# An encoder layer on one core: POOL scales the rows for the output projection from the fourth tile on, and one top-k round is moved

## The chip, the core and the metric

The kernel runs on one core of a Trainium2 chip. The metric is the device time of one execution in microseconds, as the median of several executions. The engines are PE (matrix products and transposes), DVE (elementwise work and searches), ACT (activations and copies), POOL (elementwise work and indirect DMA) and SP (which issues the plain DMAs). Each engine works through its own list of instructions in order and waits for others by semaphores.

## The reference

A prompt of 1024 tokens and a sample of 512 tokens, both 1024 wide, pass one layer. What matters here:

```
h     = rms_norm(x)
A     = attention(h)            # 512 columns
C     = conv_group(h)           # 512 columns
mixed = concat(rms_norm(A) * attn_out_g, rms_norm(C) * conv_out_g)
x1    = x + mixed @ w_out
h2    = rms_norm(x1) * ffn_norm_g
aff   = softmax(h2 @ w_router)              # 16 experts
gate, idx = top_k(aff per expert, 128 of the prompt, 64 of the sample)
y     = x1 + sum over experts of gate * swiglu_expert(h2[idx])
```

## The kernel before

The 1536 tokens are 12 tiles of 128 rows, counted here from 0: tiles 0 to 7 are the prompt, 8 to 11 the sample. The kernel has stages: input projection with the convolution beside it, attention, output projection with residual, norm and router, the choice of tokens, and then 16 experts. The change lies in the output projection, and the choice of the prompt's tokens is partly laid beside it.

For each tile the output projection goes as follows.

- `mix_rows(t)` (DVE, line 1092) fills the one buffer `mix` (128 rows by 1024 columns): each half of the columns is multiplied by its row's reciprocal norm (`cst`) and by a gain (`rowp`) in one instruction with two tensor inputs. It waits on `mT >= t`, that is, until PE has transposed tile t-1 out of `mix`. Each of the two instructions counts `m_ok` up.
- `mixed_transposes(t)` (PE, line 1512) waits for both halves and transposes them. ACT copies the high part, `mix_high` (line 732), and DVE takes the low part, `mix_low` (line 1097).
- `out_half(t, 0)` and `out_half(t, 1)` (PE, lines 1337 to 1339) make the product with `w_out` in three passes. The first half waits until the residual of tile t-1 has read the same PSUM banks (`x1_ok >= t`).
- `residual(t)` (DVE, line 1106) adds x; ACT squares the sum; `ffn_norm(t)` (DVE, lines 1110 to 1114) makes `h2`; PE transposes it (line 1534) and multiplies it with the router (line 1540).

PE's order in pass t of the loop is: transposes of tile t+1, first half of tile t, transposes of `h2` of tile t-1, second half of tile t, router of tile t-1. One exception: the transposes of tile 2 (`EARLY`) come at the end of pass 1, not at its start. DVE's order in pass t is: residual and norm of tile t-1, low part of tile t+1, rows of tile t+2. So the rows of tile 3 stand in DVE's pass 1, behind the low part of tile 2.

From pass 9 on (line 1207 and after), DVE also has the prompt's top-k: 128 values are found in 16 rounds, each with a search of 8 maxima, of their places, and a replacement (lines 1150 to 1153). The table says how many rounds stand at the end of which pass; what remains comes after the last tile.

```
ROUNDS_BESIDE = {ROT_TILES + 1: 3, ROT_TILES + 2: 4, ROT_TILES + 3: 5}
```

After the last round DVE needs the router's result for tile 11 (line 1125), and then works out the chosen rows; POOL gathers them from memory, and the first expert starts. POOL has no work between the input projection and this gather.

Of the kernel before, what the change touches and what calls it, by code (L numbers as in the profile page):

```python
# [29 lines left out]
ALU = mybir.AluOpType  # L30
# [7 lines left out]
TILES = (N_PROMPT + N_SAMPLE) // P  # L38
HD = 64
NH, NKV = 8, 2  # L40
AW = NH * HD
# [4 lines left out]
ROT_TILES = N_PROMPT // P  # L46
# [15 lines left out]

SELECT = [(0, ROT_TILES, HALF, CAP_P), (ROT_TILES, TILES, N_SAMPLE // 2, CAP_S)]
SEL_ROWS = 2 * NE
ROUNDS_BESIDE = {ROT_TILES + 1: 3, ROT_TILES + 2: 4, ROT_TILES + 3: 5}


COL_TAP, COL_BIAS = 0, NC_CONV * CONV_K
# [12 lines left out]
EARLY = 2  # L81


CV, C_STD, C_RSTD, M_SSQ, M_MS, M_STD, M_RSTD = 0, 1, 2, 3, 5, 7, 9
# [4 lines left out]
def encoder_layer_kernel(nc, x_prompt, x_sample, w_in, w_out, w_router, w_gate, w_up, w_down,  # L89
# [18 lines left out]
    with ExitStack() as ctx:  # L108
        def sem(name):
            return ctx.enter_context(nc.semaphore(name))  # L110
# [10 lines left out]
        tok = in_region(ctx, "tok", [P, TILES, AW], F32)  # L121
# [116 lines left out]
        lngb_in = sem("lngb_in"); cT = sem("cT"); c_bn = sem("c_bn"); c_var = sem("c_var"); c_cen = sem("c_cen"); a_sq = sem("a_sq")  # L238
        c_std = sem("c_std"); c_rstd = sem("c_rstd"); c_ln = sem("c_ln"); c_act = sem("c_act"); c_sq = sem("c_sq")
        m_var = sem("m_var"); m_std = sem("m_std")  # L240
        m_rstd = sem("m_rstd"); m_ok = sem("m_ok"); mT = sem("mT"); mT_h = sem("mT_h"); mT_l = sem("mT_l"); proj = sem("proj")
        xr_in = [sem(f"xr_in{i}") for i in range(2)]
        x1_ok = sem("x1_ok"); f_sq = sem("f_sq"); f_var = sem("f_var"); f_std = sem("f_std"); f_rstd = sem("f_rstd"); h2_ok = sem("h2_ok")
        y_out = [sem(f"y_out{i}") for i in range(2)]; h_out = [sem(f"h_out{i}") for i in range(2)]
# [238 lines left out]
        @block.gpsimd  # L483
        def _(pool):
            pool.memset(stat[:, 0, 4:5], 1.0).then_inc(root_one, 1)
            for c0, c1 in ((0, PAD), (PAD + N_PROMPT, N_PROMPT + 3 * PAD), (SLOT - PAD, SLOT)):
                pool.memset(conv[:, 1:, c0:c1], 0.0).then_inc(pads_zero, 1)


            pool.wait_ge(tables_in, 32)  # L490
            for x in range(2):
                for which, dst in ((0, rot_c), (1, rot_s)):
                    gain = rope_gain[:, (2 * x + which) * HD:(2 * x + which + 1) * HD]
                    pool.tensor_tensor(dst[:, x, :, :], rot_src[:, which, :, :],
                                       gain.unsqueeze(1).broadcast_to([P, ROT_TILES, HD]), ALU.mult).then_inc(rot_ready, 1)
            pool.wait_ge(rot_ready, 4)

            for tab in (rot_c, rot_s):
                pool.tensor_scalar(tab[:, 0, :, :], tab[:, 0, :, :], float(HD) ** -0.5, None, ALU.mult).then_inc(rot_ready, 1)
            pool.wait_ge(rot_ready, 6)  # L500

            for n, (g, c, t) in enumerate(TOK_STEPS):
                heads = 4 if c < 2 else NKV
                w, r, x = heads * HD, t - GROUPS[g][0], (0 if c < 2 else 1)

                def by_head(table):
                    return table[:, x, r, :].unsqueeze(1).broadcast_to([P, heads, HD])

                s_pairs = by_head(rot_s).rearrange("p h (d two) -> p h d two", two=2)
                src = qn[:, n % 2, 0:w].rearrange("p (h d) -> p h d", h=heads)  # L510
                pair = qn[:, n % 2, 0:w].rearrange("p (h d two) -> p h d two", h=heads, two=2)
                turn = q_turn[:, 0:w].rearrange("p (h d two) -> p h d two", h=heads, two=2)
                dst = tok[:, t, c * CCOLS:(c + 1) * CCOLS] if c < 2 else k_tok[:, t, :]
                pool.wait_ge(t_norm, n + 1)
                if n >= 1:
                    pool.wait_ge(rope_c, n)
                pool.tensor_tensor(turn[:, :, :, 0], pair[:, :, :, 1], s_pairs[:, :, :, 0], ALU.mult)
                pool.tensor_tensor(turn[:, :, :, 1], pair[:, :, :, 0], s_pairs[:, :, :, 1], ALU.mult).then_inc(rope_a, 1)
                pool.wait_ge(rope_a, n + 1)
                pool.tensor_tensor(src, src, by_head(rot_c), ALU.mult).then_inc(rope_b, 1)  # L520
                pool.wait_ge(rope_b, n + 1)
                pool.tensor_tensor(dst, qn[:, n % 2, 0:w], q_turn[:, 0:w], ALU.add).then_inc(rope_c, 1)

            pool.wait_ge(prompt_rows, 1)
            prompt_h_stored(pool)
            pool.sem_inc(dma_turn, 1)
            pool.indirect_dma_start(xg_p[:, :], None, h_rows, bass.IndirectOffsetOnAxis(ap=rows_p[:, 0:1], axis=0)
                                    ).then_inc(gathered, 16)
            pool.wait_ge(sample_rows, 2)
            y_stored(pool)  # L530
            pool.sem_inc(dma_turn, 1)
            pool.indirect_dma_start(xg_s[:, :], None, h_rows, bass.IndirectOffsetOnAxis(ap=rows_sg[:, 0:1], axis=0)
                                    ).then_inc(gathered_s, 16)
            pool.tensor_copy(cur_sg[:, :], rows_sg[:, 0:1]).then_inc(asked, 1)
            pool.wait_ge(asked, 1)
            pool.wait_ge(sample_rows, 3)

            def gather(e):

                pool.tensor_copy(cur_p[:, :], rows_p[:, bass.ds(e, 1)]).then_inc(cur_ok, 1)  # L540
                pool.wait_ge(cur_ok, e)
                pool.sem_inc(dma_turn, 1)
                pool.indirect_dma_start(xg_p[:, :], None, h_rows, bass.IndirectOffsetOnAxis(ap=cur_p[:, :], axis=0)
                                        ).then_inc(gathered, 16)

            def gather_pair(i):

                pool.tensor_copy(cur_sg[:, :], rows_sg[:, bass.ds(i, 1)]).then_inc(cur_s_ok, 1)
                pool.wait_ge(cur_s_ok, i)
                pool.sem_inc(dma_turn, 1)  # L550
                pool.indirect_dma_start(xg_s[:, :], None, h_rows, bass.IndirectOffsetOnAxis(ap=cur_sg[:, :], axis=0)
                                        ).then_inc(gathered_s, 16)

            def scatter(e):

                pool.tensor_copy(put_p[:, :], rows_p[:, bass.ds(e, 1)]).then_inc(put_ok, 1)
                pool.tensor_copy(put_s[:, :], rows_s[:, bass.ds(e, 1)]).then_inc(put_ok, 1)
                pool.wait_ge(put_ok, 2 * e + 2)
                pool.wait_ge(o_ok, 2 * e + 3)
                pool.sem_inc(dma_turn, 1)  # L560
                pool.indirect_dma_start(y_prompt[0], bass.IndirectOffsetOnAxis(ap=put_p[:, :], axis=0), o_p[:, :], None,  # L561
                                        compute_op=ALU.add).then_inc(added, 16)
                pool.indirect_dma_start(y_sample[0], bass.IndirectOffsetOnAxis(ap=put_s[:, :], axis=0), o_s[:, :], None,
                                        compute_op=ALU.add).then_inc(added, 16)
                pool.wait_ge(added, 32 * e + 32)
                pool.sem_inc(put_free, 1)

            pool.sem_inc(put_free, 1)
            with pool.Fori(0, NE // 2 - 1) as i:
                pool.wait_ge(xg_T, 2 * i + 1)  # L570
                gather(2 * i + 1)
                gather_pair(i + 1)
                scatter(2 * i)
                pool.wait_ge(xg_T, 2 * i + 2)
                gather(2 * i + 2)
                scatter(2 * i + 1)
            pool.wait_ge(xg_T, NE - 1)
            gather(NE - 1)
            scatter(NE - 2)
            scatter(NE - 1)  # L580
# [305 lines left out]
        def _(dve):  # L886
# [201 lines left out]
            def mix_rows(t):  # L1088
                if t:
                    dve.wait_ge(mT, t)  # L1090
                for i, (src, c0) in enumerate(((tok, 0), (conv_tok, AW))):
                    dve.scalar_tensor_tensor(out=mix[:, c0:c0 + AW], in0=src[:, t, :], scalar=cst[:, M_RSTD + i, t:t + 1],
                                             in1=mix_gain[:, c0:c0 + AW], op0=ALU.mult, op1=ALU.mult).then_inc(m_ok, 1)
# [107 lines left out]
            for t in range(TILES):  # L1201
                if t >= 1:
                    residual(t - 1)
                if t == ROT_TILES + 1:
                    softmax_max(0)
                if t == 1:
                    out_norms(1, EARLY, TILES)
                    mix_rows(EARLY)
                if t >= 1:
                    ffn_norm(t - 1)  # L1210
                if t == ROT_TILES + 1:
                    softmax_sum(0)
                if t + 1 < TILES:
                    mix_low(t + 1)
                if 1 <= t and t + 2 < TILES:
                    mix_rows(t + 2)
                if t == ROT_TILES + 1:
                    by_expert(0)
                if t in ROUNDS_BESIDE:
                    rounds(0, done, done + ROUNDS_BESIDE[t])  # L1220
                    done += ROUNDS_BESIDE[t]
            residual(TILES - 1)
# [509 lines left out]
```

## Time and profile before

| what | us |
|---|---|
| median of three runs | 2665.25 (2665.1 to 2665.53) |
| profiled execution, its own time | 2666.08 |
| span of the trace | 2664.3 |
| PE busy | 2555.7 (96% of the span) |
| DVE busy | 1848.1 (69%) |
| ACT busy | 1379.6 (52%) |
| POOL busy | 271.5 (10%) |

The profiled execution was 0.83 us longer than the median, and its span ends 1.8 us short of its own time. Busy shares are means over the whole span; they say little about one stage. A bracket behind a row of the trace is the time that the engine stood idle before it, with what ended it.

### The profile page before, as it was taken

To read this page: it belongs to the slowest core of one execution; us is meant where nothing else is said; L and a number is where in the kernel's file an instruction comes from. 1 tells how busy PE (TensorE), PEld (TensorE's weight loads), DVE (VectorE), ACT (ScalarE), POOL (GpSimd) and SP (SyncE) were. 2 spreads that over 40 slices of the span, in tenths; PEclk is the share of its full clock that TensorE was granted. 3 is DMA by queue.
4 is the path that set the end of the run, shared out by engine and by line. 5 is a ranking of instruction groups with operands and counts; after the bars stand their busy time and mean duration, and the time that the engine had idled before them with its cause. 6 is when DMAs were issued, how large, how long until landed. Compare 5 with 4: busy or idle time off the path is not lost.

```text
span 2664.3 us, 40095 instructions
## 1 busy us (share of the span) xinstructions
PE 2555.7 (96%) x15982; PEld 2352.5 (88%) x15982; DVE 1848.1 (69%) x2194; ACT 1379.6 (52%) x1673; POOL 271.5 (10%) x269
## 2 busy tenths in 40 slices
PE   8999699996996999999999999999999999999997
PEld 8888599985885989989899898999989999899996
DVE  6778799985348667667676676766767667676664
ACT  4221566667222555556565565655655555565563
POOL 3635100000000001001010010100101001010010
PEclk9999899998997999999999999999999999999999
DMA  7244000002324767778687786777768778677773
GB/s 250 104 151 174 1 1 1 1 1 104 111 102 146 235 223 255 232 240 255 221 257 234 236 253 227 249 231 249 246 222 264 229 234 261 223 252 225 242 242 114
DMA packets 339358, 499.40 MB, mean 187 GB/s; under 512 B 10224, under 2 KB 287088, under 8 KB 337264
## 3 DMA queue, kind: packets, MB, share of 16 engines
q1 hardware_dynamic: 332144, 471.76, 53.6%
q0 software_dynamic: 7040, 25.17, 3.8%
q8 instruction: 127, 2.08, 0.3%
q14 instruction: 47, 0.39, 0.0%
HBM read 457.05 MB, written 39.85 MB: 187 GB/s over the span
## 4 chain that ended last, share of the span: by engine, by line
PE 89%; DVE 6%; ACT 3%; issue 2%; DMA 0%; POOL 0%; SPq 0%; ACTq 0%; DVEq 0%; POOLq 0%
PE psum L1605 30%; PE psum L1607 14%; PE psum L1337 8%; PE psum L1338 8%; PE psum L1339 8%; PE psum L1475 5%; PE psum L1627 4%; PE psum L1628 4%; PE psum L1462 3%; PE psum L1450 2%; DVE conv L901 2%; ACT probs L676 1%; PE psum L1590 0%; PE psum L1540 0%; PE psum L1350 0%
## 5 line engine op out<-in xcount | busy, mean ns | idle before, releaser
L1239 DVE TENSOR_TENSOR w_lo<-raw,w_hi 128x2048 fp32r<-128x2048 f32 x384 | 880.2, 2292 | 495.0 <-ACT w_hi L785 492.4
L1605 PE MATMUL psum<-xgT,w_hi 128*128 128x384 f32 x4096 | 1168.6, 359 | 2.4 <-issue 2.4
L1607 PE MATMUL psum<-xgT,w_lo 128*128 128x192 f32 x4096 | 1026.5, 251 | 0.0
L785 ACT CAST w_hi<-raw 128x2048 fp32r<-128x2048 f32 x384 | 733.4, 1910 | 332.9 <-PE psum L1628 332.9
L1607 PEld LDWEIGHTS psum<-xgT,w_lo 128*128 128x128 f32 x4096 | 783.7, 191 | 0.6
L1605 PEld LDWEIGHTS psum<-xgT,w_hi 128*128 128x128 f32 x4096 | 770.4, 188 | 3.5 <-issue 2.8
L901 DVE SCALAR_TENSOR_TENSOR conv<-conv,colp 128x1024 f32<-128x1024 f32 (+1 forms) x240 | 252.5, 1052 | 5.0
L1337 PE MATMUL psum<-w_hi,hid_st 128*128 128x512 f32 x512 | 212.9, 416 | 0.0
L1338 PE MATMUL psum<-w_lo,hid_st 128*128 128x512 f32 x512 | 202.5, 396 | 0.0
L1339 PE MATMUL psum<-w_hi,hid_st 128*128 128x512 f32 x512 | 202.4, 395 | 0.0
L1627 PE MATMUL psum<-w_hi,hid_st 128*128 128x512 f32 x508 | 201.1, 396 | 0.0
L1628 PE MATMUL psum<-w_lo,hid_st 128*128 128x512 f32 x508 | 201.0, 396 | 0.0
L793 ACT COPY low_g<-psum 128x384 f32<-128x384 f32 x128 | 61.5, 481 | 253.7 <-PE psum L1607 253.7
L561 POOL DMA_INDIRECT out_dram<-o_p,put_p x16 | 25.7, 1606 | 1540.9 <-ACT o_s L832 1470.0
L1475 PE MATMUL psum<-val,probs_T 128*128 128x128 f32 x1280 | 161.6, 278 | 0.7 <-DVE tok L1019 0.7
L796 ACT COPY low_u<-psum 128x384 f32<-128x384 f32 x128 | 61.2, 478 | 190.7 <-PE psum L1607 190.7
L1475 PEld LDWEIGHTS psum<-val,probs_T 128*128 128x128 f32 x1280 | 151.2, 193 | 4.9 <-issue 2.6
L695 ACT COPY probs_T<-psum 128x512 f32<-128x512 f32 x160 | 87.5, 588 | 111.7 <-PE psum L1462 111.7
L1337 PEld LDWEIGHTS psum<-w_hi,hid_st 128*128 128x128 f32 x512 | 96.3, 188 | 23.0
L1339 PEld LDWEIGHTS psum<-w_hi,hid_st 128*128 128x128 f32 x512 | 96.2, 188 | 23.0
L1627 PEld LDWEIGHTS psum<-w_hi,hid_st 128*128 128x128 f32 x508 | 95.4, 188 | 23.1
L1628 PEld LDWEIGHTS psum<-w_lo,hid_st 128*128 128x128 f32 x508 | 95.5, 188 | 23.0
(214 smaller groups left out, 3387.8 us busy)
## 6 DMA issues: line engine op xcount, KB each, us to landing
raw<-in_w_gate_dram SPq DMA_DIRECT2D x128, 1024.0 KB, 5.3
raw<-in_w_up_dram SPq DMA_DIRECT2D x128, 1024.0 KB
raw<-in_w_down_dram SPq DMA_DIRECT2D x128, 1024.0 KB, 5.0
wi_raw<-in_w_in_dram SPq DMA_DIRECT2D x28, 256.0 KB, 5.1
wi_kept<-wi_hi SPq DMA_DIRECT2D x14, 512.0 KB, 6.0
wi_kept<-wi_lo SPq DMA_DIRECT2D x14, 512.0 KB, 6.4
wi_hi<-wi_kept SPq DMA_DIRECT2D x7, 1024.0 KB, 4.8
wi_lo<-wi_kept SPq DMA_DIRECT2D x7, 1024.0 KB, 6.9
```

Of the source, the lines that this page charges most:

```text
L695: act.copy(probs_T[:, u % 2, hf * 512:(hf + 1) * 512], psum[:, 4 + m % 3, :]).then_inc(pT_ok, 1)
L785: act.copy(w_hi[:, j % SPLIT_SLOTS, :], raw[:, j % RAW_SLOTS, :]).then_inc(e_hi, 1)
L901: dve.scalar_tensor_tensor(out=out, in0=u, scalar=tap, in1=out, op0=ALU.mult, op1=ALU.add).then_inc(conv_tap, 1)
L1239: dve.tensor_tensor(w_lo[:, j % SPLIT_SLOTS, :], raw[:, j % RAW_SLOTS, :], w_hi[:, j % SPLIT_SLOTS, :].bitcast(F32), ALU.subtract).then_in ...
L1337: pe.matmul(out, a_hi, b_hi, start=start, stop=False)
L1338: pe.matmul(out, a_hi, b_lo, start=False, stop=False)
L1339: return pe.matmul(out, a_lo, b_hi, start=False, stop=stop)
L1475: last = pe.matmul(psum[:, 7, 0:NKV * HD], probs_T[:, u % 2, i * P:(i + 1) * P], val[:, GROUPS[g][0] + i, :], start=(i == 0), stop=(i == n ...
L1605: pe.matmul(bank[:, 0:2 * CAP], w_hi[:, slot, w0:w0 + P], xgT[:, half, k, :], start=(k == 0), stop=False, skip_group_check=True)
L1607: last = pe.matmul(bank[:, 0:CAP], w_lo[:, slot, w0:w0 + P], xgT[:, half, k, 0:CAP], start=False, stop=(k == KD - 1), skip_group_check=True)
L1627: pe.matmul(psum[:, 6 + half, :], both, hi, start=first, stop=False)
L1628: last = pe.matmul(psum[:, 6 + half, :], both, lo, start=False, stop=end)
```

## The change

From tile 3 on the rows are scaled by POOL, with two instructions for each half in place of DVE's one: first the product with the row's reciprocal norm, then, after a wait on its own result (`m_half`), in place the product with the gain. DVE no longer has the rows of tiles 3 to 11. The table's entry for pass 9 goes from 3 to 4 rounds, so 3 rounds instead of 4 remain behind the last tile.

```diff
-ROUNDS_BESIDE = {ROT_TILES + 1: 3, ROT_TILES + 2: 4, ROT_TILES + 3: 5}
+ROUNDS_BESIDE = {ROT_TILES + 1: 4, ROT_TILES + 2: 4, ROT_TILES + 3: 5}
...
+            pool.wait_ge(m_rstd, 2)
+            pool.wait_ge(rows_in, 32)
+            for t in range(EARLY + 1, TILES):
+                pool.wait_ge(mT, t)
+                for i, (src, c0) in enumerate(((tok, 0), (conv_tok, AW))):
+                    part = mix[:, c0:c0 + AW]
+                    pool.tensor_scalar(part, src[:, t, :], cst[:, M_RSTD + i, t:t + 1], None, ALU.mult).then_inc(m_half, 1)
+                    pool.wait_ge(m_half, 2 * (t - EARLY - 1) + i + 1)
+                    pool.tensor_tensor(part, part, rowp[:, c0:c0 + AW], ALU.mult).then_inc(m_ok, 1)
...
-                if 1 <= t and t + 2 < TILES:
-                    mix_rows(t + 2)
```

DVE in passes 1 and 2, before: `h` is h2 and `x` is x1; the first two rows end pass 1's norm and low part.

```order
L1114 SCALAR_TENSOR_TENSOR h<-x,stat,rowp 128x1024
L1097 TENSOR_TENSOR mT_lo<-psum,mT_hi 128x1024
L1092 SCALAR_TENSOR_TENSOR mix<-tok,cst,rowp 128x512
L1092 SCALAR_TENSOR_TENSOR mix<-conv_tok,cst,rowp 128x512
L1106 TENSOR_TENSOR x<-psum,xres 128x1024
```

The same place with the change (line numbers are those of the changed file), and the first rows that POOL has for it, with what they wait on:

```order
L1124 SCALAR_TENSOR_TENSOR h<-x,stat,rowp 128x1024
L1107 TENSOR_TENSOR mT_lo<-psum,mT_hi 128x1024
L1116 TENSOR_TENSOR x<-psum,xres 128x1024
```

```order
L530 TENSOR_SCALAR mix<-tok,cst 128x512 [waits mT,rows_in,m_rstd]
L532 TENSOR_TENSOR mix<-mix,rowp 128x512 [waits m_half]
L530 TENSOR_SCALAR mix<-conv_tok,cst 128x512
L532 TENSOR_TENSOR mix<-mix,rowp 128x512 [waits m_half]
L530 TENSOR_SCALAR mix<-tok,cst 128x512 [waits mT]
```

The two rows of `mix` have left DVE's list, and the residual moved up behind the low part; on POOL four rows a tile stand in their place.

DVE at the end of pass 9, before, from the low part of tile 10 to the residual of tile 9 (each MAX row begins a round):

```order
L1097 TENSOR_TENSOR mT_lo<-psum,mT_hi 128x1024 [waits mT_h]
L1092 SCALAR_TENSOR_TENSOR mix<-tok,cst,rowp 128x512 [waits mT]
L1092 SCALAR_TENSOR_TENSOR mix<-conv_tok,cst,rowp 128x512
L1142 COPY aff<-psum 32x512 [waits a_T]
L1150 MAX top<-aff 32x8 [waits a_sel]
...
L1150 MAX top<-aff 32x8 [waits pick0]
...
L1150 MAX top<-aff 32x8 [waits pick0]
L1152 MAX_INDEX topi<-top,aff 32x8 [waits pick0]
L1153 MATCH_REPLACE aff<-top,aff 32x512
L1106 TENSOR_TENSOR x<-psum,xres 128x1024 [waits y_out1,f_sq,xr_in1,proj]
```

The same place with the change:

```order
L1107 TENSOR_TENSOR mT_lo<-psum,mT_hi 128x1024 [waits mT_h]
L1152 COPY aff<-psum 32x512 [waits a_T]
L1160 MAX top<-aff 32x8 [waits a_sel]
...
L1160 MAX top<-aff 32x8 [waits pick0]
...
L1160 MAX top<-aff 32x8 [waits pick0]
...
L1160 MAX top<-aff 32x8 [waits pick0]
L1162 MAX_INDEX topi<-top,aff 32x8 [waits pick0]
L1163 MATCH_REPLACE aff<-top,aff 32x512
L1116 TENSOR_TENSOR x<-psum,xres 128x1024 [waits y_out1,f_sq,xr_in1,proj]
```

A fourth round stands between the copy and the residual of tile 9, and the rows of tile 11 are gone from there.

## Rows read from the trace of the kernel before

**Rows 1.** Windows by stage: start:end, length, busy of PE, PEld, DVE, ACT, POOL (instructions), PE clock, DMA.

```profile
679.50:789.00 109.50, 109.50 (x597) 94.21 (x598) 42.53 (x60) 26.94 (x42) 0.00 (x0) 0.98 0.32 116
789.00:842.00 53.00, 44.47 (x223) 37.50 (x222) 45.76 (x108) 13.57 (x19) 0.00 (x0) 0.85 0.37 127
```

**Rows 2.** Timeline of PE, tiles 1 to 4: start, length, line, what, idle before.

```profile
665.31 1.97 PE L1534 MATMUL psum<-ident,h 128*128 128x128 f32 x8 [6.06 <-DVE h L1114]
...
673.53 1.03 PE L1512 MATMUL psum<-ident,mix 128*128 128x128 f32 x8
...
678.25 1.09 PE L1512 MATMUL psum<-ident,mix 128*128 128x128 f32 x8 [1.99 <-DVE mix L1092]
...
686.58 1.03 PE L1534 MATMUL psum<-ident,h 128*128 128x128 f32 x8
...
694.62 1.07 PE L1512 MATMUL psum<-ident,mix 128*128 128x128 f32 x8
```

**Rows 3.** Timeline of DVE between tiles 2 and 3.

```profile
675.65 1.23 DVE L1097 TENSOR_TENSOR mT_lo<-psum,mT_hi 128x1024 fp32r<-128x1024 f32 x1 [10.40 <-ACT mT_hi L732]
676.79 0.74 DVE L1092 SCALAR_TENSOR_TENSOR mix<-tok,cst,rowp 128x512 f32<-128x512 f32 x1
677.45 0.75 DVE L1092 SCALAR_TENSOR_TENSOR mix<-conv_tok,cst,rowp 128x512 f32<-128x512 f32 x1
678.11 1.22 DVE L1106 TENSOR_TENSOR x<-psum,xres 128x1024 f32<-128x1024 f32 x1
...
681.17 1.28 DVE L1114 SCALAR_TENSOR_TENSOR h<-x,stat,rowp 128x1024 f32<-128x1024 f32 x1
```

**Rows 4.** Timeline of POOL, the rotary tables and the first rotation.

```profile
21.51 1.28 POOL L494 TENSOR_TENSOR rot_c<-tok 128x512 f32<-128x512 f32 x1 [20.38 <-DMA tok<-in_rows_dram]
22.75 2.30 POOL L494 TENSOR_TENSOR rot_s<-tok 128x512 f32<-128x512 f32 x1
...
28.67 1.51 POOL L499 TENSOR_SCALAR rot_c<-rot_c 128x512 f32<-128x512 f32 x1
30.15 1.92 POOL L499 TENSOR_SCALAR rot_s<-rot_s 128x512 f32<-128x512 f32 x1
...
53.96 1.60 POOL L520 TENSOR_TENSOR qn<-qn,rot_c 128x256 f32<-128x256 f32 x1
55.64 0.74 POOL L522 TENSOR_TENSOR tok<-qn,q_turn 128x256 f32<-128x256 f32 x1
```

**Rows 5.** Timeline of DVE beside the first of these.

```profile
21.53 2.34 DVE L914 SCALAR_TENSOR_TENSOR conv<-conv,stat,tok 128x1024 f32<-128x1024 f32 x1
```

**Rows 6.** Timeline of DVE, passes 9 to 11 and after: rounds and residuals.

```profile
789.84 0.68 DVE L1150 MAX8 top<-aff 32x8 f32<-32x512 f32 x1
...
791.99 0.68 DVE L1150 MAX8 top<-aff 32x8 f32<-32x512 f32 x1
...
796.19 1.20 DVE L1106 TENSOR_TENSOR x<-psum,xres 128x1024 f32<-128x1024 f32 x1
...
811.16 1.20 DVE L1106 TENSOR_TENSOR x<-psum,xres 128x1024 f32<-128x1024 f32 x1
...
826.19 1.23 DVE L1106 TENSOR_TENSOR x<-psum,xres 128x1024 f32<-128x1024 f32 x1
...
839.20 0.20 DVE L1125 TENSOR_REDUCE lst<-psum 128x4 f32<-128x64 f32 x1
```

**Rows 7.** Timeline of PE, the same stretch.

```profile
797.54 0.47 PE L1337 MATMUL psum<-wo_hi,mT_hi 128*128 128x512 f32 x1 [0.38 <-DVE x L1106]
...
809.43 1.85 PE L1540 MATMUL psum<-wr_sb,h2T 128*128 128x16 f32 x16
812.51 0.72 PE L1337 MATMUL psum<-wo_hi,mT_hi 128*128 128x512 f32 x1 [1.23 <-DVE x L1106]
...
825.99 1.85 PE L1540 MATMUL psum<-wr_sb,h2T 128*128 128x16 f32 x16
830.59 1.97 PE L1534 MATMUL psum<-ident,h 128*128 128x128 f32 x8 [2.75 <-DVE h L1114]
833.66 3.60 PE L1540 MATMUL psum<-wr_sb,h2T 128*128 128x16 f32 x16 [1.10 <-ACT h2T L748]
```

More of the change, by code:

```diff
@@ L240, in encoder_layer_kernel @@
         m_var = sem("m_var"); m_std = sem("m_std")
-        m_rstd = sem("m_rstd"); m_ok = sem("m_ok"); mT = sem("mT"); mT_h = sem("mT_h"); mT_l = sem("mT_l"); proj = sem("proj")
+        m_rstd = sem("m_rstd"); m_ok = sem("m_ok"); m_half = sem("m_half"); mT = sem("mT"); mT_h = sem("mT_h"); mT_l = sem("mT_l"); proj = sem("proj")
         xr_in = [sem(f"xr_in{i}") for i in range(2)]
```

## The prediction

> **What bounds the kernel now.** I began with the windows by stage. From 679.5 to 789.0 us, the stretch of tiles 3 to 9, PE is busy for all of its 109.50 us and DVE for 42.53 [rows 1]. An instruction taken off DVE there frees time that nobody waits for. From 789 to 842 us it is the other way round: DVE is busy for 45.76 of 53 us and PE's clock falls to 0.85 in the mean. So the change has to be judged at two places: at the edge where PE's unbroken stretch begins, and behind 789 us.
>
> For the edge I read PE's timeline. PE ends the transposes of tile 2 at 673.53 + 1.03 = 674.56, does a router product, and then stands idle for 1.99 us until the rows of tile 3 are in `mix`; it starts their transposes at 678.25 [rows 2]. DVE's timeline shows why: the low part of tile 2 ends at about 676.8, and only then come the two instructions of tile 3's rows, done at 677.45 + 0.75 = 678.20 [rows 3]. After 678.25 PE has no gap until pass 10, so every microsecond by which that start moves is carried to 789 us.
>
> **Tile 3, the first that POOL does.** POOL may start when the transposes of tile 2 are done. DVE's last row ended 0.05 us before PE started, so I take 0.05 us for a hand-over: POOL starts at 674.61, which is 2.2 us earlier than DVE did. But it has four dependent steps in place of two. Their prices come from POOL's only comparable rows, 128x512 in f32 [rows 4]: a product of two tensors 1.28 us, when nothing held it up, and a product with a scalar 1.51 us; the wait on its own result costs 0.08 us (53.96 + 1.60 = 55.56, next start 55.64). One half is 1.51 + 0.08 + 1.28 = 2.87 us, two halves 5.74. The rows are ready at 674.61 + 5.74 = 680.35, PE starts at 680.40: 2.15 us later than now.
>
> The prices have bounds. The same product of two tensors took 2.30 us, and the scalar one 1.92, where DVE ran an instruction with two SBUF tensors beside it; that DVE instruction itself took 2.34 us instead of 1.28 [rows 3 to 5]. So the two engines hold each other up. In POOL's window for tile 3 DVE has the low part and the residual, both with one input in PSUM; its next instruction of the harmful kind is the norm. In the profile that starts 681.17 - 679.33 = 1.84 us after the residual's end. The residual moves up to about 676.8, ends at 678.0, and the norm falls to about 679.9, when POOL is inside its last product. In the rows the one that came second was held up, so POOL's last product should go through. Hence the undisturbed prices. The upper bound is the disturbed price throughout, 2 x (1.92 + 0.08 + 2.30) = 8.60 us, ready at 683.21, start 683.26: 5.0 later. For the lower bound I let the scalar product cost half of the two-tensor one, 0.64 us: 4.0 us in all, ready at 678.61, start 678.66: 0.4 later.
>
> The Trainium skill, "GPSIMD Engine Reference", section 3.1, puts a POOL loop body with few operations at 1.03 cycles per element, which at its 1.2 GHz would be an estimate of 0.44 us for 512 elements; section 4.1 calls one-input operations roughly line-rate. The row with 1.51 us speaks against it. By the page the start would be at 678.26, no loss at all.
>
> PE would stand idle longer, 4.1 us instead of 1.99. That hardly adds: after the idle of 6.06 us, from the start of the transposes to the end of the next half product took 673.53 - 665.31 = 8.22 us, after that of 1.99 us 686.58 - 678.25 = 8.33 [rows 2]. Both have a stretch at the lower clock. I take -0.1. Sum of this part: **+2.0 us**, bounds +0.3 and +4.9.
>
> **Tiles 4 to 11.** From the end of tile 3's transposes at 679.34 to the start of tile 4's at 694.62 POOL has 15.3 us for its 5.7, or even 8.6 [rows 2]. The later tiles have the same loop. PE doesn't wait: 0. What is taken off DVE, nine tiles times about 1.4 us (676.79 to 678.20), lies beside PE's busy stretch: 0 as well. At the end of pass 9, where DVE becomes the bound, the rows of tile 11 stood ahead of a copy that waited for PE in any case: 0. Should POOL hold up DVE's norms by 1.3 us, `h2` is needed by PE only after half a tile (686.58 against 682.45 for the norm's end); 0.
>
> **The round that moves.** A round is 791.99 - 789.84 = 2.15 us [rows 6]. Behind the last tile one goes, which looks like a gain of 2.15. But beside pass 9 DVE is already the later one: PE waits 0.38 us for the residual of tile 9 at 797.54, and 1.23 us for that of tile 10 at 812.51 [rows 7]. A fourth round moves the residual of tile 9 from 796.19 to 798.34. From there DVE's list is the chain: norm, low part, four rounds, residual of tile 10 (796.19 to 811.16 now), norm, five rounds, residual of tile 11 (to 826.19). Both move by 2.15, to 813.31 and 828.34. Does PE become later than that? If the idle before 799.69 takes its clock down, the price is about that of pass 11 against pass 10: 825.99 - 812.51 = 13.48 against 809.43 - 797.54 = 11.89, so 1.6 us. Tile 10's product would then end at 799.69 + 13.48 = 813.17, just ahead of the residual at 813.31, and the wait of 1.23 us at pass 11 shrinks to nothing. So PE stays beside DVE, no later.
>
> Behind the last tile DVE has 2.15 us less and starts 2.15 us later: it ends the rounds where it did. The router of tile 11, however, follows the last norm and moves by the full 2.15: it ends at 833.66 + 3.60 = 837.26 now, 839.41 then, and DVE needs it at 839.20. That is **+0.2 us**. The round is moved along the chain, not off it. The gathers and the first expert follow DVE's list and shift with it.
>
> **Sum.** 2666.08 + 2.0 + 0.2 = 2668.3 for the profiled execution. The median of the runs lies 0.83 below that execution, so the forecast for the median is **2667.5 us**, +2.2 us or 0.08%. A measurement of this kernel can tell about 0.2%, 5.3 us, from no change; so the forecast is "no measurable change", with the sign on the slow side.
>
> **Rivals.**
> *A: the scalar product is cheap on POOL.* With 0.64 us for it the rows of tile 3 are 0.4 late, and the sum is +0.5: 2665.8. The trace has only two such rows, both on a table of 8 x 64 columns, so a flat row of 512 could be quicker; against it: the two-tensor product on the same tables took 1.28. Chance 0.18. The Trainium skill, "GPSIMD Engine Reference", section 4.1, points this way, and no row here bears it out.
> *B: POOL is held up all along, the slow side.* If its four steps take the disturbed price, PE starts 5.0 us late: 2665.25 + 4.9 + 0.2 = 2670.4. It decides from 8.85 us for the four steps on (2.2 each), where the loss passes 5.3 us. For it: each disturbed row lost 1 us to one DVE instruction. Against it: only one such instruction falls near the window. Chance 0.13, a little less than half of it beyond the bound.
> *C: the moved round is a true gain.* Then -2.15 + 2.0: 2665.1. That needs PE to be later than DVE at the residual of tile 9; the 0.38 us of idle on PE says that it isn't. Chance 0.10. A and C together give +0.3 - 2.15, 2663.4, still within 0.2%.
> *D: POOL too slow for the loop.* From 15 us a tile on, PE would wait at every tile, with more than 10 us lost at the first alone: above 2675. Chance 0.03.
>
> **How the numbers follow.** The forecast has 0.52, the four rivals 0.44, something unseen 0.04. Forecast, A, C and half of B lie within 0.2%: 0.89 with most of the unseen; slower by more: B's rest, D and a little, 0.08; faster by more has no mechanism that I can work out: 0.03. The range from 2664.8 to 2670.2 holds the forecast with its bounds, A and C, and leaves out D, much of B and A with C.
>
> **What the profile after will show.** The transposes of tile 3 start near 680.4, and the idle before them is about 4.1 us, put down to POOL. POOL's scalar products take about 1.5 us and its two-tensor products 1.3, more where a norm of DVE falls on them. PE has no gap before tile 4 to 9. The first product of tile 10 waits some 2.5 us for the residual of tile 9, and that of tile 11 hardly at all. The time from the residual of tile 9 to the first line behind the rounds stays 43.0 us, less the round that went ahead of it, plus 0.2. I am wrong if PE's idle before tile 3 stays near 2 us, if POOL's steps take over 2.2 us each, or if the residual of tile 9 starts no later, counted from the transposes of tile 3.

## The result and the profile after

| | before | changed |
|---|---|---|
| median of 20 runs each, us | 2666.31 | 2669.78 |
| profiled execution, its own time | 2666.08 | 2670.45 |
| span of its trace | 2664.3 | 2668.6 |

The ratio is 1.0013, 95% interval 1.0007 to 1.0019: 3.5 us slower (1.9 to 5.1), where 2.2 us were forecast. It is below the 0.2% that the forecast took for its bound, and with 20 runs it is clear of zero.

POOL's timeline of the changed kernel, tile 3 (columns as in [rows 4]):

```profile
675.56 1.56 POOL L530 TENSOR_SCALAR mix<-tok,cst 128x512 f32<-128x512 f32 x1 [385.98 <-PE psum L1520]
677.21 1.27 POOL L532 TENSOR_TENSOR mix<-mix,rowp 128x512 f32<-128x512 f32 x1
678.46 1.57 POOL L530 TENSOR_SCALAR mix<-conv_tok,cst 128x512 f32<-128x512 f32 x1
680.11 1.26 POOL L532 TENSOR_TENSOR mix<-mix,rowp 128x512 f32<-128x512 f32 x1
```

The four steps take 5.81 us from the first start to the last end. DVE's timeline beside them:

```profile
676.44 1.22 DVE L1107 TENSOR_TENSOR mT_lo<-psum,mT_hi 128x1024 fp32r<-128x1024 f32 x1 [10.52 <-ACT mT_hi L742]
677.58 1.21 DVE L1116 TENSOR_TENSOR x<-psum,xres 128x1024 f32<-128x1024 f32 x1
...
680.63 1.82 DVE L1124 SCALAR_TENSOR_TENSOR h<-x,stat,rowp 128x1024 f32<-128x1024 f32 x1
```

The low part and the residual, each with one input in PSUM, keep their 1.2 us. The norm began inside POOL's last product and took 1.82 us instead of 1.28; POOL's product kept its 1.26. The next seven norms, from 700.14 to 786.74, begin inside POOL's scalar product (the first of them while POOL's runs from 699.76 to 701.33), and there each takes 1.38 us, only 0.10 more. PE's timeline, which answers to [rows 2]:

```profile
674.32 1.03 PE L1520 MATMUL psum<-ident,mix 128*128 128x128 f32 x8
...
681.42 1.97 PE L1520 MATMUL psum<-ident,mix 128*128 128x128 f32 x8 [4.37 <-POOL mix L532]
...
690.54 1.03 PE L1542 MATMUL psum<-ident,h 128*128 128x128 f32 x8
```

From the transposes of tile 2 to those of tile 3 it is 7.10 us, before 4.72: +2.38. From there to the transposes of h2 it is 9.12 us, before 8.33: +0.79. The windows show the clock there: start and end, length, busy of PE, PEld, DVE, ACT, POOL, then the granted clock as a share of 2.4 GHz, and the DMA's share and GB/s. The changed kernel first, then the kernel before:

```profile
681.40:683.00 1.60, 1.58 (x8) 1.58 (x9) 1.05 (x1) 0.00 (x0) 0.00 (x0) 0.50 0.00 0
683.00:687.00 4.00, 4.00 (x11) 3.16 (x10) 1.22 (x1) 1.01 (x1) 3.42 (x3) 0.50 0.77 262
687.00:690.50 3.50, 3.50 (x16) 2.86 (x15) 0.00 (x0) 0.00 (x0) 2.27 (x2) 0.97 0.00 0
```

```profile
678.30:679.40 1.10, 1.04 (x8) 0.81 (x8) 1.03 (x1) 0.04 (x1) 0.00 (x0) 1.00 0.00 0
679.50:682.50 3.00, 3.00 (x7) 2.42 (x8) 1.65 (x4) 2.12 (x4) 0.00 (x0) 0.50 0.43 175
```

Before, the clock was still at its full 2.4 GHz for the transposes, which took 1.09 us, and then at 1.2 GHz (0.50) for the 3 us of the second window and a little on either side. In the change it was at 1.2 GHz from the start of the transposes, which took 1.97 us, until 687, 5.6 us in all.

DVE behind 789 us, which answers to [rows 6], with the copy ahead of the rounds and the first line behind them. The kernel before has the copy here:

```profile
789.12 0.68 DVE L1142 COPY aff<-psum 32x512 f32<-32x512 f32 x1 [1.46 <-PE psum L1547]
```

The changed kernel:

```profile
793.08 0.68 DVE L1152 COPY aff<-psum 32x512 f32<-32x512 f32 x1 [2.48 <-PE psum L1555]
...
802.30 1.20 DVE L1116 TENSOR_TENSOR x<-psum,xres 128x1024 f32<-128x1024 f32 x1
...
817.28 1.20 DVE L1116 TENSOR_TENSOR x<-psum,xres 128x1024 f32<-128x1024 f32 x1
...
832.18 1.20 DVE L1116 TENSOR_TENSOR x<-psum,xres 128x1024 f32<-128x1024 f32 x1
...
843.27 0.23 DVE L1135 TENSOR_REDUCE lst<-psum 128x4 f32<-128x64 f32 x1 [0.18 <-PE psum L1548]
```

And PE there, for [rows 7]:

```profile
803.65 0.77 PE L1345 MATMUL psum<-wo_hi,mT_hi 128*128 128x512 f32 x1 [2.53 <-DVE x L1116]
...
816.93 1.85 PE L1548 MATMUL psum<-wr_sb,h2T 128*128 128x16 f32 x16
818.64 0.48 PE L1345 MATMUL psum<-wo_hi,mT_hi 128*128 128x512 f32 x1
```

The residuals of tiles 9, 10 and 11 stand 14.98 and 14.90 us apart (before 14.97 and 15.03): the same list, begun later. PE waits 2.53 us ahead of tile 10 and no longer ahead of tile 11. From the copy to the first line behind the rounds it is 793.08 to 843.27, 50.19 us; before, the copy started at 789.12 and the line at 839.20, so 50.08: +0.11. DVE now waits 0.18 us there for the router.

So the ledger from the transposes of tile 2 to the line behind the rounds is +2.38, +0.79 and +0.11, together 3.28 us, against 3.47 in the medians. Between the h2 transposes of tile 1 and the copy nothing changed: 793.08 - 690.54 = 102.54 us, before 789.12 - 686.58 = 102.54. From the line to the first product of the experts it is 868.94 - 843.27 = 25.67 us, before 865.07 - 839.20 = 25.87, so nothing was lost there. The two profiled executions themselves lie 4.37 us apart; 0.79 of that stood there before the transposes of tile 2 began (674.32 against 673.53). That start differs by up to 2.2 us among the traces of this document (672.14 to 674.38), with POOL's rows and without them, so it is taken for scatter.

### The profile page after: what moved, and what is told of

Its sections match the earlier page's. It is cut to its first block, busy times and chain, and to the rows that moved or that the text cites. A ratio compares the mean times of both kernels' runs of the same rounds, so it can differ in the third digit from the quotient of the medians.

```text
span 2668.6 us, 40114 instructions
## 1 busy us (share of the span) xinstructions
PE 2557.1 (96%) x15982; PEld 2354.3 (88%) x15982; DVE 1836.2 (69%) x2176; ACT 1379.4 (52%) x1673; POOL 322.6 (12%) x305
## 4 chain that ended last, share of the span: by engine, by line
PE 88%; DVE 6%; ACT 3%; issue 2%; POOL 1%; DMA 0%; SPq 0%; ACTq 0%; POOLq 0%; DVEq 0%
PE psum L1613 30%; PE psum L1615 14%; PE psum L1345 7%; PE psum L1346 7%; PE psum L1347 7%; PE psum L1483 5%; PE psum L1635 4%; PE psum L1636 4%; PE psum L1470 3%; PE psum L1458 2%; DVE conv L911 2%; PE psum L1548 1%; ACT probs L686 1%; PE psum L1598 0%; DVE top L1160 0%
```

## Experiments

Theory 1 is the one of the prediction: the loss lies at tile 3, and the moved round is moved along DVE's chain. Theory 2: the round is a true gain of 2.15 us, and POOL's rows cost so much more. The interval of each ratio below is about 0.09% on either side, 2.4 us, so a single verdict of 1 or 2 us rests on the traces as well. Each trace shows one execution.

**The round alone.**

```diff
-ROUNDS_BESIDE = {ROT_TILES + 1: 3, ROT_TILES + 2: 4, ROT_TILES + 3: 5}
+ROUNDS_BESIDE = {ROT_TILES + 1: 4, ROT_TILES + 2: 4, ROT_TILES + 3: 5}
```

> DVE keeps all rows; only the table goes to 4 rounds beside pass 9. Theory 1 (the round moves along DVE's chain): the residual of tile 9 starts 2.15 us later, counted from the copy ahead of the rounds, the first line behind the last round comes within 0.3 us of its old distance from that copy, time +0.2 us. Theory 2 (a round less behind the last tile is a true gain): -2.15 us, and POOL's rows then cost 5.6 us in the whole change.

Measured 2666.40 against 2666.27, ratio 1.0003 (0.9994 to 1.0012). The gain of 2.15 us isn't there; theory 2 falls, since the interval ends at -1.6 us. One thing was not expected. DVE's timeline has a new wait at the residual of tile 10:

```profile
787.61 0.68 DVE L1142 COPY aff<-psum 32x512 f32<-32x512 f32 x1 [1.47 <-PE psum L1547]
...
813.02 1.23 DVE L1106 TENSOR_TENSOR x<-psum,xres 128x1024 f32<-128x1024 f32 x1 [1.15 <-PE psum L1339]
...
839.03 0.23 DVE L1125 TENSOR_REDUCE lst<-psum 128x4 f32<-128x64 f32 x1 [0.17 <-PE psum L1540]
```

From the copy to the line behind the rounds it was 51.42 us here, 1.3 more than before, where theory 1 allowed 0.3; the median shows no such loss (+0.1). PE's windows behind its 2.53 us of idle:

```profile
798.20:801.00 2.80, 2.80 (x7) 2.22 (x8) 0.35 (x3) 2.77 (x5) 0.00 (x0) 0.50 0.46 187
801.00:804.00 3.00, 3.00 (x9) 2.32 (x8) 2.97 (x3) 0.64 (x1) 0.00 (x0) 0.50 0.32 126
```

The clock stayed at 1.2 GHz for nearly 6 us, in the changed kernel's execution only for some 3 us behind the same idle (803.70 to 807.00 had 0.55 in the mean). Tile 10 took PE 812.83 - 798.18 = 14.65 us here, 816.93 - 803.65 = 13.28 there and 11.89 in [rows 7], where it was not slowed.

**The clock behind the moved round.** The round alone, with work for PE while it waits:

```diff
+                    if t == ROT_TILES + 2:
+                        for _ in range(20):
+                            pe.transpose(psum[:, 0, 2 * P:3 * P], ident[:, :], ident[:, :])
                     if t:
                         pe.wait_ge(x1_ok, t)
```

> The round alone (4 beside pass 9, DVE keeps the rows), with 20 transposes of the identity into unused columns of a bank while PE waits ahead of tile 10. If the 1.15 us that DVE waited for PE at the residual of tile 10 came from the lower clock behind that idle: tile 10 takes 11.9 us on PE in place of 14.7, DVE doesn't wait there, and from the copy ahead of the rounds to the first line behind them it is 50.3 us in place of 51.4; time 0 to -1 us against the round alone. If the clock has no part in it: as the round alone.

Measured 2665.76 against 2666.16, ratio 0.9999 (0.9990 to 1.0008). The windows of PE, at the filled idle and behind it:

```profile
797.20:799.60 2.40, 2.34 (x22) 2.10 (x20) 2.39 (x5) 0.00 (x0) 0.00 (x0) 1.00 0.00 0
799.80:803.00 3.20, 3.20 (x14) 2.66 (x15) 0.64 (x3) 3.17 (x5) 0.00 (x0) 1.00 0.41 164
```

The clock stayed full, DVE didn't wait at tile 10, and from copy to line it was 839.41 - 789.32 = 50.09 us, as in the kernel before to 0.01. So in this trace the moved round itself is worth nothing, and what it can cost is the slow clock behind the wait that it makes for PE.

**POOL alone.**

```diff
-ROUNDS_BESIDE = {ROT_TILES + 1: 4, ROT_TILES + 2: 4, ROT_TILES + 3: 5}
+ROUNDS_BESIDE = {ROT_TILES + 1: 3, ROT_TILES + 2: 4, ROT_TILES + 3: 5}
```

The edit is against the changed kernel.

> POOL scales the rows from tile 3 on; the table stays at 3 rounds beside pass 9. Theory 1: all of the change's loss, +3.2 us against before (about 2.4 of POOL's later end at tile 3, 0.8 of lower clock behind the longer idle). Theory 2: +5.6 us.

Measured 2669.41 against 2666.27, ratio 1.0013 (1.0003 to 1.0022): +3.1 us, as theory 1 has it. PE's timeline:

```profile
672.35 1.03 PE L1520 MATMUL psum<-ident,mix 128*128 128x128 f32 x8
...
679.45 1.97 PE L1520 MATMUL psum<-ident,mix 128*128 128x128 f32 x8 [4.37 <-POOL mix L532]
```

The transposes of tiles 2 and 3 are again 7.10 us apart, and the h2 transposes follow at 688.40, 8.95 us later: +2.38 and +0.62, together 3.00 us.

**POOL from tile 4 on**, DVE keeps tile 3 at its old place:

```diff
-            for t in range(EARLY + 1, TILES):
+            for t in range(EARLY + 2, TILES):
...
                     mix_low(t + 1)
+                if t == 1:
+                    mix_rows(EARLY + 1)
```

> As the change, but DVE scales tile 3 at its old place, POOL tiles 4 to 11. Theory 1 (the loss lies at tile 3 alone): PE's idle ahead of tile 3 is back at 2.0 us, time 0 to +0.3 us against before. Theory 2 (POOL's rows cost at every tile): eight ninths of 5.6 us less 2.15, +2.8 us.

Measured 2667.21 against 2666.27, ratio 1.0006 (0.9997 to 1.0015). The idle ahead of tile 3 is back at 1.99 us (677.70 behind 672.98, 4.72 us), and to the h2 transposes it is 8.26 us. The +0.9 us of the median is more than the 0.3 that theory 1 allowed. In the traced execution it is 51.46 us from copy to line (788.50 to 839.96), 1.4 more than before: the long slow stretch at tile 10 came here too. Whether that is the 0.9 us of the median is not shown. The interval (-0.8 to +4.0 us) holds both theories; the trace decides for theory 1, with no loss at tile 3 and, from the h2 transposes of tile 1 to the transposes of tile 10, 94.64 us as in the kernel before.

**PE kept at work while it waits for tile 3.**

```diff
+                if t == EARLY:
+                    for _ in range(38):
+                        pe.transpose(psum[:, 0, 0:P], ident[:, :], ident[:, :])
                 if t + 1 < TILES and t + 1 != EARLY:
                     mixed_transposes(t + 1)
```

> As the change, with 38 transposes of the identity into an unused bank on PE while it waits for tile 3's rows; their result is read by nobody. Theory 1 with the clock as part of the loss: tile 3's transposes start as late as in the change, but they and the 24 products behind them take 6.4 us instead of 9.1, so -2.7 us against the change and +0.8 against before. If only POOL's lateness counts and the clock doesn't: as the change, +3.5 against before.

Measured 2667.58 against 2666.27, ratio 1.0006 (0.9997 to 1.0015): +1.3 us where +0.8 was expected, and 2.2 us below the changed kernel's 2669.78. The interval is too wide to settle it; PE's timeline does:

```profile
675.23 4.34 PE L1572 MATMUL psum<-ident 128*128 128x128 f32 x38
679.79 1.09 PE L1520 MATMUL psum<-ident,mix 128*128 128x128 f32 x8 [0.21 <-POOL mix L532]
...
686.21 1.04 PE L1542 MATMUL psum<-ident,h 128*128 128x128 f32 x8
```

The start is as late as in the change (679.79 behind 672.66, 7.13 us), but what follows takes 6.42 us in place of 9.12: 2.70 us of the slow clock. The kernel before pays 1.91 of these itself (8.33), the change 0.79 more. The long slow stretch at tile 10 came in this execution too: from copy to line it was 839.92 - 788.75 = 51.17 us, 1.1 more than before.

**POOL with twice the work in tiles 4 to 11.** Two more products with 1.0 for each half:

```diff
...
+                    for _ in range(2 if t > EARLY + 1 else 0):
+                        pool.tensor_scalar(part, part, 1.0, None, ALU.mult).then_inc(m_half, 1)
+                        halves += 1
+                        pool.wait_ge(m_half, halves)
...
```

> As the change, but for tiles 4 to 11 POOL passes each half twice more, each time a product with 1.0 with a wait on its own result: 12.6 us a tile in place of 5.9, by the 1.57 us that a scalar product took. PE's gap between two transposes of rows is 13.3 us. If tiles 4 to 11 cost nothing as long as POOL fits into that gap: the same time as the change, +3.5 us against before. If POOL's load itself costs (by holding up DVE or PE): clearly more, some +5 us or beyond.

Measured 2669.76 against 2666.16, ratio 1.0012 (1.0003 to 1.0021), +3.6 us: as the change. One stretch of six tiles from both, this run first, then the change:

```profile
696.30:782.80 86.50, 86.50 (x481) 74.70 (x480) 24.36 (x30) 19.62 (x30) 69.19 (x48) 1.00 0.30 110
```

```profile
696.90:783.40 86.50, 86.50 (x481) 74.66 (x480) 24.33 (x30) 19.61 (x30) 34.24 (x24) 1.00 0.30 110
```

POOL is busy 69.19 us instead of 34.24, and PE has no gap in either. POOL's load in tiles 4 to 11 costs nothing.

**Rows of tile 3 ahead of the low part on DVE** (kernel before, nothing on POOL):

```diff
+                if t == 1:
+                    mix_rows(EARLY + 1)
                 if t + 1 < TILES:
                     mix_low(t + 1)
-                if 1 <= t and t + 2 < TILES:
+                if 2 <= t and t + 2 < TILES:
                     mix_rows(t + 2)
```

> The kernel before, with DVE's rows of tile 3 put ahead of the low part of tile 2, where DVE waits for ACT; nothing on POOL, 3 rounds beside pass 9. If the start of tile 3 on PE is what sets the rest: its transposes start about 1.0 us sooner behind those of tile 2 (3.7 in place of 4.7 us), and with an idle of only 1 us perhaps without the lower clock behind it: -1.0 to -2.5 us. If that edge were covered by something later: 0.

Measured 2663.20 against 2666.54, ratio 0.9988 (0.9979 to 0.9997): 3.3 us faster. PE's timeline and the clock behind it:

```profile
678.11 1.06 PE L1514 MATMUL psum<-ident,mix 128*128 128x128 f32 x8 [1.04 <-DVE mT_lo L1097]
...
684.81 1.03 PE L1536 MATMUL psum<-ident,h 128*128 128x128 f32 x8
```

```profile
680.00:684.80 4.80, 4.80 (x22) 3.89 (x21) 4.06 (x6) 1.39 (x4) 0.00 (x0) 1.00 0.65 224
```

The start is 0.96 us sooner (678.11 behind 674.35, 3.76 us), and with an idle of 1.04 us the clock stayed full: 6.70 us in place of 8.33. Together 2.6 us, just past the end of the expectation; the interval of the median's 3.3 us (0.8 to 5.6) contains that.

**The top-k begun sooner, without and with POOL's rows.** PE's transposes of the softmax move from the end of the first half product of tile 9 into it:

```diff
                                     k == 0, k == KD - 1)
+                    if t == ROT_TILES + 1 and half == 0 and k == 4:
+                        affinity_transposes(0)
...
-                if t == ROT_TILES + 1:
-                    affinity_transposes(0)
```

The first run is the kernel before with this and the fourth round, the second the kernel with POOL from tile 4 on with this.

> The kernel before with 4 rounds beside pass 9, and PE's transposes of the softmax for the top-k moved from the end of the first half product of tile 9 into its middle (behind the fifth of eight column blocks). DVE's rounds could start 2.8 us sooner, but the rows of tile 11 (1.4 us on DVE) stand ahead of them: copy 1.4 us sooner. If DVE's list from that copy on is the chain: -1 us against before. If not: 0 or the +0.1 of the round alone.

> As the run before this one, with POOL scaling tiles 4 to 11. Now nothing of DVE stands ahead of the copy but the low part of tile 10: copy 2.7 us sooner, the residual of tile 9 0.5 us sooner than in the kernel before in spite of the fourth round, PE without a wait there. Theory: -2.4 us against before, so that the rows' move pays 1.3 us here. If the rows on DVE never matter: the same as with DVE's rows.

Measured 2665.06 and 2664.25 against 2666.54, ratios 0.9997 (0.9988 to 1.0006) and 0.9990 (0.9981 to 0.9999): -1.5 and -2.3 us. The times alone can't tell the two apart; the traces can. From the transposes of tile 10 to the line behind the rounds it was 837.42 - 780.91 = 56.51 us without POOL, 838.43 - 782.77 = 55.66 with it, and 839.20 - 781.22 = 57.98 before. DVE ahead of the copy, without POOL and with it:

```profile
785.94 0.74 DVE L1092 SCALAR_TENSOR_TENSOR mix<-tok,cst,rowp 128x512 f32<-128x512 f32 x1
786.60 0.74 DVE L1092 SCALAR_TENSOR_TENSOR mix<-conv_tok,cst,rowp 128x512 f32<-128x512 f32 x1
787.26 0.67 DVE L1142 COPY aff<-psum 32x512 f32<-32x512 f32 x1
```

```profile
786.97 1.21 DVE L1107 TENSOR_TENSOR mT_lo<-psum,mT_hi 128x1024 fp32r<-128x1024 f32 x1
788.11 0.67 DVE L1152 COPY aff<-psum 32x512 f32<-32x512 f32 x1
```

Only here does the rows' move pay: the copy comes 5.34 us behind the transposes of tile 10 instead of 6.35. That is 1.0 us rather than the 1.3 expected, and 0.85 of it arrives at the line; DVE's 128x128 product for the softmax took 0.73 us beside POOL instead of 0.29.

The second trace shows one thing more, at tile 3, whose rows DVE scales there as in the kernel before:

```profile
679.09 1.97 PE L1522 MATMUL psum<-ident,mix 128*128 128x128 f32 x8 [1.99 <-DVE mix L1102]
```

Behind the same idle of 1.99 us the transposes ran at 1.2 GHz here, and the h2 transposes followed 9.03 us later (688.12) instead of 8.33.

**All three together.**

> Rows of tile 3 ahead of the low part on DVE, POOL for tiles 4 to 11, early transposes for the top-k, 4 rounds beside pass 9. If the two edges add up: -3.4 to -4.9 us against before, 0.13 to 0.18%.

Measured 2659.85 against 2666.54, ratio 0.9976 (0.9967 to 0.9985): 6.7 us faster than the kernel before, 10 faster than the change's 2669.78. That is more than the 3.4 to 4.9 us expected. From the transposes of tile 2 to the line behind the rounds it took 834.25 - 673.63 = 160.62 us, before 839.20 - 673.53 = 165.67: 5.05, also a little past the expectation. From the line to the first product of the experts it was 0.35 us less than before (859.77 - 834.25 = 25.52). The rest of the 6.7 lies further on or in the scatter, and was not followed.

## Why the prediction came out right, and what was mis-sized

**The bound.** Right: DVE's freed time beside PE's unbroken stretch was worth nothing, and the start of tile 3 was carried through unchanged.

**Tile 3 on POOL.** Right in kind: 2.15 us late was forecast, 2.38 measured. The undisturbed price was the one to take. Of the missing 0.23 us, 0.16 is the hand-over, since POOL started 0.21 us behind the end of PE's transposes and not 0.05, and 0.07 is the four steps, 5.81 us in place of 5.74; the scalar product takes 1.56 us (1.51 in [rows 4]). Rival A, a cheap scalar product, fell: all 18 scalar products of this trace (1.56 to 1.62 us) were dearer than all 18 two-tensor ones (1.26 to 1.31). The Trainium skill, "GPSIMD Engine Reference", section 4.1, has one-input operations at roughly line-rate and two-input ones as the slow kind; this run shows the opposite order, 1.56 against 1.27 us. Rival B, the disturbed price, fell too: it was DVE's norm that was held up, by 0.54 us, and no product of POOL took longer where a norm fell on it, though the prediction had allowed for that. Its support was also weaker than stated: of the disturbed rows in [rows 4] only the two-tensor one lost 1 us, the scalar one lost 0.41. The Trainium skill, "GPSIMD Engine Reference", section 8, names contention with DVE instructions of two SBUF inputs; the trace agrees, the norm lengthened and the two with a PSUM input did not.

**The clock.** This is the term that was off: -0.1 was forecast for the longer idle, +0.79 measured. I compared one stretch behind an idle of 6.06 us with one behind 1.99 us and took the price for the same at any length. What differs is whether the clock is already down when the transposes begin (1.97 us for them instead of 1.09). Behind the idle of 4.37 us it was down in all three traces that have it, with 9.12, 8.95 and 9.11 us to the h2 transposes. Behind 1.99 us it was still up in five of six traces, with 8.21 to 8.36 us, and down in the sixth, with 9.03. So the +0.79 goes with the longer idle in most executions, not in all, and what decides it is open. Keeping PE at work took away 2.70 us at tile 3, so it is shown, not only argued, that the slow clock is the cost there.

**Tiles 4 to 11.** Right: no gap on PE, and POOL with twice the load changed nothing. Rival D fell.

**The moved round.** Right: +0.11 against +0.2, and rival C fell with the round alone. The step "PE stays beside DVE, no later" was too bold. It rested on a margin of 0.14 us (813.17 against 813.31) and a price of 1.6 us for the slow clock at tile 10. The price was 13.28 - 11.89 = 1.39 us in the changed kernel, where the step held, and 14.65 - 11.89 = 2.76 with the round alone, where it failed by 1.15 us. That the changed kernel's trace shows the short stretch is luck.

**The sum.** +2.2 forecast, +3.5 measured; 0.9 of the difference is the clock, 0.2 POOL's start and price. The absolute forecast of 2667.5 was also made against a median of three runs that lay 1.1 below that of 20. Both errors go the same way, and 2669.78 lies only 0.4 below the upper end of the range.

## What to carry to other kernels

Work that is taken off an engine pays only where that engine is waited for: here nine tiles of rows off DVE were worth nothing until the start of the top-k was moved to where these rows stood in the way. When work goes to a slower engine, look at the first tile: in the steady state POOL had 13 us for its 6, but at the edge every microsecond counted. And an idle of PE can have two prices, the wait and the slow clock behind it; at tile 3 one microsecond of wait less was worth 2.6.

## What the runs showed of the hardware that I had not expected

POOL's product of a 128x512 f32 tile with one scalar per row takes longer (1.56 to 1.62 us) than its product of two such tiles (1.26 to 1.31). DVE's norm, with two SBUF inputs, loses more when it begins inside the second (1.82 us) than inside the first (1.38) against 1.28 alone.

An idle of 2.53 us on PE ahead of the same product at tile 10 was followed by some 3 us at 1.2 GHz in two traces (the change and POOL with twice the work) and by 5 to 6 us in three others (the round alone, POOL from tile 4 on, PE kept at work). The length of the idle does not decide by itself whether the clock falls: an idle of 1.04 us left it at 2.4 GHz, one of 1.23 us did not ([rows 7], 0.72 us for the first product), and one of 1.41 us in the kernel before left it there again, with 1.00 granted over the 6 us behind it:

```profile
653.53 0.47 PE L1337 MATMUL psum<-wo_hi,mT_hi 128*128 128x512 f32 x1 [1.41 <-DVE x L1106]
```
